# GLU output and convolution of a streaming encoder: layout moves from SBUF to SBUF, one transfer per phase, instead of through DRAM

### Which function is being tuned?

```python
h = _rmsnorm(x, g_mix)
z = h @ w_in                       # GLU value (512) | GLU gate (512) | pool input (512)
c = a * jax.nn.sigmoid(gt)
c_pad = jnp.concatenate([conv_buf, c], axis=1)       # 30 rows of history
cv = depthwise_conv(c_pad, conv_w) + conv_b          # width 31, 512 channels
cv = _layernorm(cv, ln_g, ln_b)                      # over channels
cv = cv * jax.nn.sigmoid(cv)
...                                                  # pm: trailing means of the pool input, a 128x128 map per group
x = x + jnp.concatenate([cv, pm], axis=-1) @ w_out
x = x + jnp.square(jax.nn.relu(_rmsnorm(x, g_ffn) @ w_ff1)) @ w_ff2
x = x + jax.nn.sigmoid(_rmsnorm(x, g_ple) @ w_gate) * (p[i] @ w_ple)
```

### Which lines change?

The GLU writes its result into a buffer in cv's memory, ordered phase, block, token, with four columns of history ahead of each row (the history is now kept in channel order, and is copied from the GLU buffer rather than from c2). Eight transfers, one for each phase, bring it straight into c2. The convolution's PSUM is copied to a staging buffer (half of it in h's memory, half in memory that the p and acc buffers now share), and eight transfers for each half of the channels bring it back; the layer norm reads and writes it as a strided view. The load of p is now issued after those transfers. Buffers that share memory are ordered by guards, waits that do not count as a write. LEAD goes from 2 to 4.

```diff
-LEAD = 2
+LEAD = 4
...
-        hist_c = sb("hist_c", [128, DEPTH, NG, 4], BF16); hist_cB = [Buf() for _ in range(DEPTH)]
+        hist_c = sb("hist_c", [128, DEPTH, 4 * P, 4], BF16); hist_cB = [Buf() for _ in range(DEPTH)]
...
+            t.W = 4 + t.N
+            t.glu = t.cv.bitcast(BF16).reshape([128, KD * T])[:, 0:4 * P * t.W]
+            t.gluB = [Buf() for _ in range(4)]; t.gluH = Buf()
+
+            t.conv = t.cv.reshape([128, 4 * T]); t.convB = [Buf() for _ in range(4)]
+            t.stgB = [Buf() for _ in range(2)]
             t.hidB = [Buf() for _ in range(KD)]
-            t.p = sb(name + "_p", [128, 2, T], BF16); t.pB = Buf(); t.pD = SemObj(nc, st, name + "_pd")
-            t.acc = sb(name + "_acc", [128, T], F32); t.accB = Buf()
+            t.pa = sb(name + "_pa", [128, 2, T], F32)
+            t.p = t.pa.bitcast(BF16).reshape([128, 4, T])[:, 0:2, :]; t.pB = Buf(); t.pD = SemObj(nc, st, name + "_pd")
+            t.acc = t.pa[:, 1, :]; t.accB = Buf()
+            t.stg = [t.hy[:, 0:2, :].rearrange("p k t -> p (k t)"), t.pa[:, :, :].rearrange("p k t -> p (k t)")]
+            t.stgG = [t.hB[0:4], [t.pB, t.accB]]
             t.yD = [SemObj(nc, st, "%s_yd%d" % (name, i)) for i in range(2)]
-            t.dc = dscratch(name + "_dc", [128, 4 * T], BF16); t.dcB = [Buf() for _ in range(4)]
-            t.dcD = [SemObj(nc, st, "%s_dcd%d" % (name, i)) for i in range(4)]; t.c2D = SemObj(nc, st, name + "_c2d")
-            t.dv = dscratch(name + "_dv", [4, 128, T], F32); t.dvB = [Buf() for _ in range(4)]
-            t.dvD = [SemObj(nc, st, "%s_dvd%d" % (name, i)) for i in range(4)]
-            t.XD = [SemObj(nc, st, "%s_Xd%d" % (name, i)) for i in range(4)]
-            t.c2 = sb(name + "_c2", [128, NG, 4 + T // P], BF16); t.c2h = Buf(); t.c2in = Buf()
+            t.cD = SemObj(nc, st, name + "_cd")
+            t.vD = [SemObj(nc, st, "%s_vd%d" % (name, i)) for i in range(2)]
+            t.c2 = sb(name + "_c2", [128, NG, 4 + T // P], BF16); t.c2in = Buf()
...
-                                                         op0=ALU.add, op1=ALU.mult), [bka[1], sg[1]], [t.hidB[m]])
-            yield Step(SP, [(dc_view(t, m), t.hid[:, m, 0:T].rearrange("p (b n) -> p b n", b=P))], [t.hidB[m]], [t.dcB[m]],
-                       cost=0.4, dma=(t.dcD[m], 3.5))
+            gv = t.glu.rearrange("p (b m w) -> p b m w", b=P, m=4)[:, :, m, 4:4 + N]
+            yield dve(t, lambda e: e.scalar_tensor_tensor(out=gv, in0=sg[0][:, 0:T].rearrange("p (b n) -> p b n", b=P), scalar=1.0,
+                                                         in1=bka[0][:, 0:T].rearrange("p (b n) -> p b n", b=P), op0=ALU.add, op1=ALU.mult),
+                      [bka[1], sg[1]], [t.gluB[m]], guard=t.hidB)
             put(cwf[m])
             if last is not None:
...
         def c_in(t, ti, l, cwf, c2ok):
-            T, N = t.T, t.N
+
+            N, W = t.N, t.W
+            gv = t.glu.rearrange("p (q w) -> p q w", w=W)
             if t is tS:
...
-                yield act(t, lambda e: e.activation(out=t.c2[:, :, 0:4], in_=hist_c[:, l, :, :], func=AF.Copy),
-                          [hist_cB[l]], [t.c2h], n=128)
+                yield act(t, lambda e: e.activation(out=gv[:, :, 0:4], in_=hist_c[:, l, :, :], func=AF.Copy),
+                          [hist_cB[l]], [t.gluH], n=128, guard=t.hidB)
             for f in cwf:
                 yield f
-            yield Step(SP, [(t.c2[:, :, 4:4 + N], t.dc.rearrange("p (g n) -> p g n", g=NG))], t.dcB, [t.c2in],
-                       cost=0.4, dma=(t.c2D, 7.0))
+            c2 = t.c2[:, :, :].rearrange("p q w -> p (q w)")
+            yield Step(SP, [(c2[CH * b:CH * b + CH, :], t.glu[:, 4 * W * b:4 * W * b + 4 * W]) for b in range(P)],
+                       t.gluB + [t.gluH], [t.c2in], cost=0.4 * P, dma=(t.cD, 3.0))
+            if t is not tS:
+                yield act(t, lambda e: e.activation(out=hist_c[:, l, :, :], in_=gv[:, :, N:N + 4], func=AF.Copy),
+                          t.gluB, [hist_cB[l]], n=128, prio=2)
+                put(c_saved[(ti, l)])
             put(c2ok)
-            if t is not tS:
-                yield act(t, lambda e: e.activation(out=hist_c[:, l, :, :], in_=t.c2[:, :, N:N + 4], func=AF.Copy),
-                          [t.c2in], [hist_cB[l]], n=128, prio=2)
-                put(c_saved[(ti, l)])
-
-        def conv_out(t, m, bk, Xf):
+
+        def cview(t, m):
+
+            T = t.T
+            return t.conv[:, 2 * T * (m // 2):2 * T * (m // 2) + 2 * T].rearrange("p (a m n) -> p a m n", a=P, m=2)[:, :, m % 2, :]
+
+        def ph(v, t):
+            return v[:, 0:t.T].rearrange("p (a n) -> p a n", a=P)
+
+        def conv_out(t, m, bk, ok):
             T, N = t.T, t.N
-            cst = t.cv[:, m, :]
-            hb = [t.hidB[2 * m], t.hidB[2 * m + 1]]
-            yield act(t, lambda e: e.activation(out=cst, in_=bk[0][:, 0:T], func=AF.Copy), [bk[1]], hb)
+            hf = m // 2
+            sv = t.stg[hf].rearrange("p (g m n) -> p g m n", g=8, m=2)[:, :, m % 2, :]
+            yield act(t, lambda e: e.activation(out=sv, in_=bk[0][:, 0:T].rearrange("p (g n) -> p g n", g=8), func=AF.Copy),
+                      [bk[1]], [t.stgB[hf]], guard=t.stgG[hf])
             give(banks, bk)
-            yield Step(SP, [(t.dv[m], cst)], hb, [t.dvB[m]], cost=0.4, dma=(t.dvD[m], 3.2))
-            src = t.dv[m].rearrange("(a c) (g n) -> c g a n", a=P, g=8).rearrange("c g a n -> (c g) a n")
-            yield Step(SP, [(t.cv[:, m, :].rearrange("p (a n) -> p a n", a=P), src)], [t.dvB[m]], hb, cost=0.4, dma=(t.XD[m], 4.0))
-            put(Xf[m])
+            put(ok)
+
+        def conv_back(t, hf, oks, Xf):
+
+            T, N = t.T, t.N
+            for f in oks:
+                yield f
+            o = 2 * T * hf
+            yield Step(SP, [(t.conv[:, o + 2 * N * a:o + 2 * N * a + 2 * N],
+                             t.stg[hf][CH * a:CH * a + CH, :].rearrange("p (g r) -> p g r", g=8)) for a in range(P)],
+                       [t.stgB[hf]], t.convB[2 * hf:2 * hf + 2], cost=0.4 * P, dma=(t.vD[hf], 3.0), guard=t.gluB + [t.gluH])
+            for f in Xf:
+                put(f)
...
-                yield act(t, lambda e, m=m, xb=xb: e.activation(out=xb[0][:, 0:T], in_=t.cv[:, m, :], func=AF.Identity, bias=tcol(l, C_CB, m)),
+                yield act(t, lambda e, m=m, xb=xb: e.activation(out=ph(xb[0], t), in_=cview(t, m), func=AF.Identity, bias=tcol(l, C_CB, m)),
                           XB[m], [xb[1]], prio=0, extra=0.08)
...
-                yield dve(t, lambda e: e.tensor_tensor(out=t.cv[:, m, :], in0=t.cv[:, m, :], in1=mean[0][:, 0:T], op=ALU.add),
+                yield dve(t, lambda e: e.tensor_tensor(out=cview(t, m), in0=cview(t, m), in1=ph(mean[0], t), op=ALU.add),
...
 
-        def load_p(t, src, ok):
-            yield Step(POOL, [(t.p[:, :, :], src.rearrange("k p t -> p k t"))], [], [t.pB], cost=0.9, prio=3, after=60.0, dma=(t.pD, 8.0))
+        def load_p(t, src, Xf, ok):
+            for f in Xf:
+                yield f
+            yield Step(POOL, [(t.p[:, :, :], src.rearrange("k p t -> p k t"))], [], [t.pB], cost=0.9, prio=3, dma=(t.pD, 8.0), guard=[t.stgB[1]])
             put(ok)
...
+                    spawn(load_p(t, info["p"][l], Xf, p_ok))
+                    cof = flags(4)
+                    for i in range(2):
+                        spawn(conv_back(t, i, cof[2 * i:2 * i + 2], Xf[2 * i:2 * i + 2]))
...
-                        bk = yield MM(pairs, [SB[m], t.c2h, t.c2in], [], 8 * NK * 0.03, t.prio)
-                        spawn(conv_out(t, m, bk, Xf))
+                        bk = yield MM(pairs, [SB[m], t.c2in], [], 8 * NK * 0.03, t.prio)
+                        spawn(conv_out(t, m, bk, cof[m]))
...
-        m["cc"] = f(c.reshape(DEPTH, 4, P, 4, CH, 8).transpose(0, 2, 4, 5, 3, 1)).reshape(DEPTH, 128, NG * 4)
+        m["cc"] = f(c.reshape(DEPTH, 4, P, 4, CH, 8).transpose(0, 4, 5, 2, 3, 1)).reshape(DEPTH, 128, NG * 4)
```

More of the change, by code:

```diff
@@ L137, with __init__ @@
     __slots__ = ("E", "fns", "reads", "writes", "per", "cost", "prio", "after", "pool", "table", "dma", "task", "seq", "ready",
-                 "tile", "slack")
-    def __init__(self, E, fns, reads=(), writes=(), per=(), cost=0.4, prio=1, after=0.0, pool=None, table=None, dma=None, slack=0.0):
+                 "tile", "slack", "guard")
+    def __init__(self, E, fns, reads=(), writes=(), per=(), cost=0.4, prio=1, after=0.0, pool=None, table=None, dma=None, slack=0.0,
+                 guard=()):
         self.E = E
+        self.guard = guard
         self.fns = fns
@@ L156, in estimate @@
     def estimate(self):
-        t = max(self.after, ready_time(self.E, _deps(self.reads, self.writes)))
+        t = max(self.after, ready_time(self.E, _deps(self.reads, list(self.writes) + list(self.guard))))
         for i, b in enumerate(self.per):
@@ L176, in emit @@
         fns = self.fns if self.pool is None else self.fns(res[0])
-        E.wait(_deps(self.reads, writes))
```

(32 more changed lines are left out.)

### Where does the old version spend its time?

The page is one execution under the profiler, slowest core; times in us unless marked ns, Lnnn a source line. Parts: engine busy times, 40 slices in busy tenths (PEclk is TensorE's granted clock), DMA queues, the critical chain, the costliest instruction groups (busy, mean ns, idle before and its releaser), DMA issues.

```text
span 6335.0 us, 105884 instructions; the slowest of 8 cores (6254.2 to 6335.0 us)
## 1 busy us (share of the span) xinstructions
PE 5797.0 (92%) x33615; PEld 2716.5 (43%) x33615; DVE 3099.3 (49%) x5218; ACT 2474.1 (39%) x4269; POOL 1699.3 (27%) x2384
## 2 busy tenths in 40 slices
PE   4898997997978999999999899999999899999998
PEld 2444444444433444444444344444444344444443
DVE  3546546445354454455545444545454444454454
ACT  2425335235144343344334434433444343343343
POOL 2223123123132222222222322222222222222232
PEclk8999998998989999999999999999999999999999
DMA  9577665767656556565655656565565755556553
GB/s 187 130 153 145 139 139 119 156 132 164 136 143 177 152 158 184 159 185 158 190 164 156 189 165 186 159 185 164 153 184 165 203 162 169 166 151 187 158 162 117
DMA packets 737499, 1021.76 MB, mean 161 GB/s; under 512 B 491600, under 2 KB 503504, under 8 KB 728784
## 3 DMA queue, kind: packets, MB, share of 16 engines
q0 software_dynamic: 234560, 790.86, 46.4%
q1 hardware_dynamic: 502416, 224.13, 14.1%
HBM read 943.94 MB, written 186.38 MB: 178 GB/s over the span
## 4 chain that ended last, share of the span: by engine, by line
PE 76%; DMA 13%; DVE 5%; issue 3%; ACT 2%; SPq 1%; POOL 1%; DVEq 0%; ACTq 0%; POOLq 0%
PE bank L514 76%; DMA ring<-wall 3%; DMA ring<-wbf 2%; DMA tB_dc<-tB_cv 1%; DMA tB_c<-tB_dc 1%; DMA tA_x<-xp 1%; DVE psA L802 1%; DMA taps<-cw 1%; DVE tA_h L596 1%; DMA tB_x<-xp 1%; DMA hstg<-cpl 1%; DMA tA_c<-tA_dc 1%; SPq L185 1%; DVE tB_h L596 1%; DVE psB L802 1%
## 5 line engine op out<-in xcount | busy, mean ns | idle before, releaser
L514 PE MATMUL bank<-tA_h,ring 128*128 128x512 bf16 x7680 | 1787.0, 387 | 157.7 <-DVE tA_h L596 56.4
L514 PE MATMUL bank<-tB_h,ring 128*128 128x512 bf16 x7680 | 1756.3, 383 | 38.9 <-ACT tB_h L730 24.8
L185 POOL DMA_DIRECT2D ring<-wbf x1104 | 596.5, 540 | 2752.0 <-PE bank L514 2690.2
L514 PEld LDWEIGHTS bank<-tA_h,ring 128*128 128x128 bf16 x7680 | 755.1, 99 | 1106.2 <-issue 258.0
L514 PEld LDWEIGHTS bank<-tB_h,ring 128*128 128x128 bf16 x7680 | 754.3, 99 | 971.2 <-issue 95.3
L514 PE MATMUL bank<-tA_cv,ring 128*128 128x512 bf16 x4096 | 926.1, 381 | 0.1
L514 PE MATMUL bank<-tB_cv,ring 128*128 128x512 bf16 x4096 | 918.5, 379 | 7.4 <-DMA ring<-wbf 7.0
L848 DVE TENSOR_TENSOR tA_x<-bank,tA_x 128x512 f32<-128x512 f32 x640 | 437.8, 691 | 610.4 <-PE bank L514 608.7
L848 DVE TENSOR_TENSOR tB_x<-bank,tB_x 128x512 f32<-128x512 f32 x640 | 437.0, 690 | 533.3 <-PE bank L514 531.7
L855 ACT ACTIVATE tA_cv<-bank 128x512 bf16<-128x512 f32 x512 | 303.4, 596 | 887.6 <-PE bank L514 886.5
L514 PEld LDWEIGHTS bank<-tB_cv,ring 128*128 128x128 bf16 x4096 | 400.0, 98 | 492.1 <-issue 13.9
(11 more groups left out here) (143 smaller groups left out, 4478.3 us busy)
## 6 DMA issues: line engine op xcount, KB each, us to landing
ring<-wbf POOLq DMA_DIRECT2D x1104, 512.0 KB, 4.2
ring<-wall POOLq DMA_DIRECT2D x184, 512.0 KB, 6.8
wbf<-ring POOLq DMA_DIRECT2D x184, 512.0 KB, 7.4
Smat<-sbf SPq DMA_DIRECT2D x48, 1280.0 KB, 14.8
sbf<-Smat SPq DMA_DIRECT2D x16, 1280.0 KB, 9.1
tA_dv<-tA_cv SPq DMA_DIRECT2D x64, 256.0 KB, 4.3
tA_cv<-tA_dv SPq DMA_DIRECT2D x64, 256.0 KB, 5.1
tB_dv<-tB_cv SPq DMA_DIRECT2D x64, 256.0 KB, 3.3
```

The lines of the kernel that those rows point to most:

```text
L185: E.eng.dma_start(out=out, in_=in_).then_inc(D.sem, 16)
L514: return [lambda e, q=q: e.matmul(q[0], lhsT=q[1], rhs=q[2], start=q[3], stop=q[4]) for q in pairs_of(bk)]
```

### What were the times without the change?

| | before |
|---|---|
| time, median of 3 (lowest to highest) | 6318.16 us (6298.03 to 6332.63) |
| the profiled execution: its time, span of the slowest core | 6336.09 us, 6335.0 us |
| spans of the 8 cores | 6254.2 to 6335.0 us |
| TensorE matmul busy | 5797.0 us (92%), 33615 matmuls |
| VectorE, ScalarE, GpSimd busy | 3099.3, 2474.1, 1699.3 us |
| granted TensorE clock by core | 0.962 to 0.967 |
| DMA packets; under 512 B | 737499; 491600 |
| TensorE's share of the chain that ended last | 76%; DMA 13% |

### What was expected?

TensorE was taken to bound the kernel, with 538.0 us winnable; 50 us from the detours, 20 from weight waits and 10 from LEAD sum to 80 us, giving 6235 us, from 6130 to 6325.

### Faster or slower?

The edit saved 1.0% of the run time.

The changed kernel takes 6254.81 us (median), the kernel before 6332.73 us in the same series: a ratio of 0.9897, with a 95% interval of 0.9870 to 0.9924. That is 65 us, 1.0%, against a forecast of 6235 us and a range of 6130 to 6325.

What follows compares the result with a forecast made beforehand.

Steps and rivals of the forecast that it cites:

- TensorE sets the end: Whole kernel: TensorE is busy 5797.0 of 6335.0 us; only the remaining 538.0 us can be won unless its clock changes.
- The detours: GLU to convolution and convolution to layer norm: 60% of TensorE's 86.3 us of waits comes back, about 50 us.
- the length of the ways: Each detour: 9.4 us through DRAM becomes 7 us (2.9 us of issues, one landing of about 4), some 2.5 us shorter.
- The strongest way to the other side: Eight queued transfers outlast the pair and GpSimd stops behind them: 2 us lost per tile-layer, about 6380 us; slower 0.10.
- Fewer pieces, 20 us from the weights: SyncE's queue: pieces per tile-layer fall from about 12,800 to 3,072, share to near 5%, weight waits perhaps 20 us shorter.
- LEAD, 10 us: First pass: the larger LEAD gives tA and tB more distance, put at 10 us.

### Why was the prediction right, and which of its terms were not?

**The main cause.** The kernel got faster because TensorE stands less: its waits, in the mean of the 8 cores, fell from 484.1 to 410.3 us, and the whole change took 0.9897 of the time before, 65 us less. Two of its waits make that up, each shorter by some 38 us; all others together changed by 2.5. The first is the wait for the convolution's input, and it is the change itself: the GLU's output gets there on a shorter way, and this wait fell from 61.3 to 23.0 us (on the slowest cores from 73.6 to 25.7). With that part alone, and LEAD at 2 as before, the kernel took 0.9932 (0.9884 to 0.9980) and the wait was 25.3 us; with the way back from SBUF to SBUF alone it took 0.9998 (0.9969 to 1.0028), and the wait was 63.2. (The later load of p is in both.) With the ways lengthened again in the changed kernel's order of work, the wait rose to 95.8 us. The second is the wait for the sums of squares of the other norms, and it goes with the order of work, which the scheduler made from the new estimates and the new LEAD: it fell from 80.2 to 42.2 us, and stayed at 42.2 when the ways were lengthened in that order.

**TensorE sets the end: right.** The prediction said that only its 538.0 us without a matmul can be won. On core 7, whose matmul records are complete in both profiles, TensorE is busy for 5802.1 us of 6242.5 after the change and for 5797.0 of 6335.0 before: the whole gain is idle time.

**The detours: 39.5 of about 50 us, and all from one of the two.** The prediction put 60% of 86.3 us on both ways together; it left out tA's wait for c2 (11.2 us), where after the change all of the profiled core's wait for c2 stands. The waits for the convolution's input gave 47.9 us (73.6 to 25.7; averaged over the cores 38.3), the layer norm's squares took 8.4 us back (23.9 to 32.3; averaged over the cores 2.1): 39.5 us net. The step that failed is the length of the ways. It took the rows of the way back (4.3 and 5.1 us) for both. The GLU's own pair lands in 4.9 and 8.4 us, some 13 us, and for tB in its last layer 14.3 us passed from the last GLU result to the convolution. It took 0.36 us for an issue; the new issues take 0.60 us, eight of them 5.1 us. So by these rows the GLU's way fell from 13 to about 9 us (4.8 us of issues and a landing of 4.2), more than the 2.5 us it allowed, and the way back did not fall at all: in the same place 16.1 us before and 16.9 us after from the first eviction to the last squares. There the old writes and reads went block by block, two issues a block, and the squares of a block could begin as it landed; now sixteen issues stand in one queue, for 11.0 us.

The Trainium skill, DMA: Bandwidth & Descriptors, section "Issuing engines are not separate DMA queues", calls the time on the sequencer to start a DMA usually small relative to the DMA itself. One transfer here agrees, 0.60 us of issue beside landings of 2.4 to 4.2 us; but issues on one queue add up, and eight of them (4.8 us) are longer than the landing. The same page of the Trainium skill, "Rules for kernel authors", advises to merge many small transfers and says that those under 64 KB pay mostly overhead. The trace agrees: the sample tile's transfers of 8 KB on the way back land in 1.8 and 2.7 us, the large tiles' of 64 KB in 2.4 to 3.3 us.

**The strongest way to the other side** was that eight transfers in a row take longer than the pair, and that GpSimd, which issues the weights, stops behind them at the load of p: 2 us lost in each of 32 tile-layers, about 6380 us. On the way back they do take longer, by 0.8 us for tB in its last layer (by 2.1 us counted from the last eviction), but TensorE's wait for the squares grew by 8.4 us in all on the slowest cores, not by 64, and its waits for weights, taken together, did not grow (109.9 to 101.1). The danger was real all the same: with unread copies in front, which made the ways of a large tile in each layer some 13 us longer (5 to the convolution and 8 back), and the order of all other engines held, the kernel took 6612.57 us. That is 358 us for an estimated 32 x 13 = 416 us of added way, nearly the loss per microsecond that the prediction reckoned with.

**Fewer pieces, 20 us from the weights: not shown.** The packets of SyncE's queue fell by 343,872, near the (12,800 - 3,072) x 32 = 311,296 counted from the diff for the two large tiles; but the queue's share fell only from 14.1% to 10.5%, not to 5%: the small pieces had taken less of the DMA engines' time than reckoned. The wait for weights that the prediction named, 63.2 us, did fall by 24.2 us on the profiled cores, but the other row of weights, those of the first pass, rose by 15.4, so that both together fell by 8.8 us (109.9 to 101.1). Nor does the fall need fewer pieces: in the mean of the cores the named row is 30.2 us before, 13.8 after, and 18.9 with LEAD 4 alone and all packets as before.

**LEAD, 10 us: not there.** With both ways through SBUF, LEAD 2 gives 0.9898 (0.9841 to 0.9955) and LEAD 4 0.9897. In the old kernel LEAD 4 alone does win, 0.9934 (0.9882 to 0.9987), with 62.6 us of waits for the convolution's input left. The gains do not add up. In part LEAD and the shorter way win the same wait: the one for the other norms' sums of squares (80.2 us before, mean of the cores) is 53.6 with LEAD 4 alone, 55.2 with the GLU's way alone and 42.2 with both. The rest of it the runs do not show.

**Luck in the sum.** That 80 us were forecast and 65 measured is in part luck. The 10 us for LEAD and most of the 20 for the weights did not come, and the wait for the other norms' sums of squares, which the prediction did not have, gave 38.0 us in the mean of the cores in their place.

**Is it the way, or the scheduler's order for it?** The order of work is fixed by estimates, and an order that fits better might have won without a shorter way. The old kernel with its estimates raised to what the landings show took 1.0031 (0.9994 to 1.0068): the waits for the convolution's input fell to 31.0 us on core 6, and those for the squares rose to 84.4. With the lengthened ways, telling the scheduler of them won back 188 of 358 us in the one execution measured, and 170 stayed. So length counts by itself; an order made for other lengths costs on top. And an order counts by itself too, as LEAD 4 alone shows in the old kernel.

**What stays open.** Of the 79.5 us by which TensorE's waits fell on the profiled cores, 47.0 stand at the sums of squares of the other norms (89.3 to 42.3). That wait goes with the order of work and not with the length of the ways: 42.2 us in the mean of the cores in the changed kernel and in the same order with longer ways. Why the new orders serve the norms better, the runs do not show. Nor does a run give the share of the shorter way in microseconds of the kernel's time: none kept the changed order with the GLU's way alone at its old length, so the two are told apart by TensorE's waits only.

### What carries over to other kernels?

When transfers are split to avoid a round trip, count the issues on their queue with their own measured duration: a pair of dependent transfers of 13 us gave way to eight issues and one landing of 9 us and won (0.9932), while four overlapping pairs gave way to sixteen issues and won nothing (0.9998). Price a way by the rows of its own transfers, not by those of a neighbour that looks alike. In this kernel, whose order of work is fixed from estimates, ways that grew past their estimates cost most of their growth (358 us for some 416), and true estimates alone only moved the wait. A change of estimates also makes a new order, which can win or lose by itself; lengthening the ways with the order held told the waits of the one from those of the other.

### What did the runs show of the hardware?

An issue on SyncE's queue took 0.36 us for the old writes to dc (median of 64), and 0.60 us for each of the new transfers to c2 (median of 128).

TensorE's granted clock (a share of 2.4 GHz, mean over the span) was lower where TensorE waited more. It was 0.971 to 0.974 on the cores of the changed kernel, with 410.3 us of waits in their mean, 0.962 to 0.967 before, with 484.1 us, and 0.946 to 0.948 with the lengthened ways, with 680.6 us. On core 7 the busy time of the same 33615 matmuls was 5797.0 us before and 5802.1 us after the change, and rose to 5900.0 us with the lengthened ways. Of the 358 us that the longer ways cost, about 100 are therefore matmul time, not waiting:

```profile
PE 5900.0 (89%) x33615; PEld 2748.7 (42%) x33615; DVE 3103.8 (47%) x5222; ACT 2468.9 (37%) x4263; POOL 1682.4 (25%) x2384
```
